# Up products over both halves of the tokens at once, the first up pieces taken token by token, and a regrouped sliding attention

**Profiler page.** One profiled execution on the slowest core, in us unless ns is written; L12 is line 12 of the kernel. 1 busy time (PEld: TensorE's weight loads), 2 busy tenths in 40 slices (PEclk: granted clock), 3 DMA queues, 4 the chain that ended last, 5 costly groups with the idle time before them and its releaser, 6 DMA issues. The chain is left out here.

```text
span 1593.2 us, 19830 instructions
## 1 busy us (share of the span) xinstructions
PE 1423.5 (89%) x6631; PEld 1017.4 (64%) x6631; DVE 1002.8 (63%) x1887; ACT 697.5 (44%) x1328; POOL 862.7 (54%) x809
## 2 busy tenths in 40 slices
PE   7999989777777888888779998999999988999998
PEld 6777954333333333333336877799988777899987
DVE  4895896666666666666543658456754695457643
ACT  5545524333222333222324553555645634656544
POOL 2331777777777777777763322257525340656514
PEclk9999999999999988888999999999999999999999
DMA  9295799999999999999998412467566431556560
GB/s 317 73 169 188 252 369 409 409 409 410 410 410 410 409 409 409 410 410 410 409 408 300 133 53 69 117 185 207 162 215 212 161 116 43 157 160 184 185 218 27
DMA packets 216880, 414.77 MB, mean 260 GB/s; under 512 B 13194, under 2 KB 117106, under 8 KB 216818
## 3 DMA queue, kind: packets, MB, share of 16 engines
q0 software_dynamic: 73728, 268.47, 42.6%
q1 hardware_dynamic: 142946, 145.46, 29.8%
q10 hardware_dynamic: 144, 0.04, 0.0%
HBM read 409.73 MB, written 4.19 MB: 260 GB/s over the span
## 5 line engine op out<-in xcount | busy, mean ns | idle before, releaser
L2221 PE MATMUL ps<-expert_rows,proj 128*128 128x512 f32 x1024 | 510.1, 657 | 113.1 <-DMA expert_rows<-in_peer_v,route_idx 112.5
L2221 PEld LDWEIGHTS ps<-expert_rows,proj 128*128 128x128 f32 x1024 | 210.3, 210 | 412.3 <-issue 375.0
L1548 DVE CUSTOM_DVE_ANT_0 expert_rows<-expert_rows,ps 128x1024 f32<-128x1024 f32 x240 | 290.3, 1211 | 217.3 <-DMA expert_rows<-in_peer_u,route_idx 216.9
L569 POOL TENSOR_TENSOR weights_lo<-weights_raw,weights_hi 128x512 fp32r<-128x512 f32 x140 | 184.8, 1357 | 381.0 <-ACT weights_hi L415 342.9
L639 POOL DMA_INDIRECT expert_rows<-in_peer_u,route_idx x256 | 248.3, 970 | 91.8 <-issue 78.4
L620 POOL DMA_INDIRECT expert_rows<-in_peer_v,route_idx x256 | 246.3, 962 | 78.1 <-issue 72.0
L1952 PE MATMUL ps<-x_normT_hi,weights_hi 128*128 128x256 f32 x816 | 231.5, 284 | 3.0 <-DVE x_normT_lo L1205 2.0
L1954 PE MATMUL ps<-x_normT_hi,weights_lo 128*128 128x256 f32 x816 | 230.9, 283 | 0.0
L1953 PE MATMUL ps<-x_normT_lo,weights_hi 128*128 128x256 f32 x816 | 230.9, 283 | 0.0
L415 ACT CAST weights_hi<-weights_raw 128x2048 fp32r<-128x2048 f32 x90 | 169.6, 1917 | 95.7 <-PE ps L1954 66.7
L905 ACT ACTIVATE proj<-proj 128x4 f32<-128x4 f32 x64 | 13.1, 205 | 399.1 <-DVE proj L1548 399.0
(11 more groups left out here) (318 smaller groups left out, 2034.4 us busy)
## 6 DMA issues: line engine op xcount, KB each, us to landing
weights_raw<-in_ffn_up SPq DMA_DIRECT2D x88, 512.0 KB, 5.0
weights_raw<-in_ffn_down SPq DMA_DIRECT2D x22, 1024.0 KB, 5.1
weights_raw<-in_ab_w_in SPq DMA_DIRECT2D x14, 1024.0 KB, 5.6
weights_raw<-in_w_in SPq DMA_DIRECT2D x12, 1024.0 KB, 7.8
weights_raw<-in_ple_gate SPq DMA_DIRECT2D x8, 1024.0 KB, 6.2
weights_raw<-in_c_w_in SPq DMA_DIRECT2D x6, 1024.0 KB, 5.5
weights_raw<-in_w_out SPq DMA_DIRECT2D x4, 1024.0 KB, 12.3
weights_raw<-in_peer_w_query SPq DMA_DIRECT2D x4, 1024.0 KB, 11.5
```

What stands on the lines that cost most here:

```text
L569: ins = pool.tensor_tensor(w.lo[:, c], w.raw[:, c], w.hi[:, c].bitcast(F32), ALU.subtract)
L1548: ins = nc.vector.tensor_tensor_reduce(out=rows, in0=rows, in1=tokens, scale=1.0, scalar=0.0, op0=ALU.mult, op1=ALU.add, accum_out=r_dot[: ...
L2221: ins = pe.matmul(PS[:, (J[f"peer_{t}"] + m) % 8, :], DIAG[:, b % 2, k, :], vbuf[n][:, m * BANK:(m + 1) * BANK], start=False, stop=False, ...
```

**Starting point.**

| what | before |
|---|---|
| median of 3 runs (1593.83 to 1595.79) | 1595.4 us |
| profiled execution, its own time | 1595.05 us |
| its span | 1593.2 us |
| TensorE matmul busy | 1423.5 us (89%) |
| VectorE busy | 1002.8 us (63%) |
| GpSimd busy | 862.7 us (54%) |
| ScalarE busy | 697.5 us (44%) |
| mean granted TensorE clock, share of full | 0.957 |

**Task.**

```python
def hgrn2(q, f_pre, i, lb):
    ...
        rel = jnp.where(causal[:, :, None], b[:, :, :, None, :] - b[:, :, None, :, :], -jnp.inf)
        scores = jnp.einsum('bhtk,bhsk,bhtsk->bhts', qc, kc, jnp.exp(rel))
        ...

def sliding_window_attention(q, k, v, sinks, rel_bias):
    ...
        logits = jnp.einsum('bqhgd,bkhd->bhgqk', qn, kn) * scale + bias
        logits = jnp.where(mn, logits, -jnp.inf)
        m = jnp.maximum(jnp.max(logits, axis=-1, keepdims=True), sink)
        e = jnp.exp(logits - m)
        w = e / (jnp.sum(e, axis=-1, keepdims=True) + jnp.exp(sink - m))
        return jnp.einsum('bhgqk,bkhd->bqhgd', w, vn)

def conv_glu_ffn(h, w_up, conv_w, conv_b, w_down):
    u = h @ w_up                       # 1024 -> 2 * 2816
    u = lax.conv_general_dilated(...) + conv_b    # 3 taps along the tokens, per column
    gate, up = jnp.split(u, 2, axis=-1)
    return (jax.nn.silu(gate) * up) @ w_down
```

**Modification.** An up piece now writes two banks, one for each group of 128 columns (gate and up). For each weight block the upper part is multiplied with the upper and the lower tokens in one product of 512 columns, which land side by side in a bank; the product of the lower weights with the upper tokens (256 columns) is added to the first half. ScalarE copies the second half to SBUF, VectorE adds the first half to it, and all three taps read this sum in SBUF. The first two pieces are multiplied token by token instead, with the tokens as the stationary operand: the half for the first token tile stands before and behind the transposes of the norm, and the result is transposed back later. The lower parts of these two pieces are taken by VectorE instead of GpSimd. Three of the recurrence's six levels get their differences from a matmul with a constant matrix and their exponentials straight from PSUM, in tiles of their own. In the sliding attention ScalarE instead of VectorE copies keys and queries out of PSUM, the scores of the first two units follow each other in the middle of the last norm, the sink's arithmetic is shortened by one operation ahead of the exponentials, the second pair of queries is transposed later, and GpSimd's splits of the output weights wait for later steps. Counts of `spin` change with that.

```diff
+        X_BOTH = place("x_normT", [P, O_B + 2048 + KC * S - O_T], O_T, F32R)
+        XHI = X_BOTH[:, 0:KC * S].rearrange("p (c t) -> p c t", c=KC)
+        UP_TOKENS = XN[:, 0, :]
         XN_PLE = place("x_norm_ple", [P, TT, D], O_SCR)
-        XLO = place("x_normT_lo", [P, KC, S], O_B + 2048, F32R)
+        XLO = X_BOTH[:, O_B + 2048 - O_T:].rearrange("p (c t) -> p c t", c=KC)
...
+        def up_parts(j0, q):
+
+            b, o = (j0 + 2 * q) % 8, UP_SUM[:, q, :].rearrange("p (g t) -> p g t", g=2)
+            if b < 7:
+                return [(o, PS[:, b:b + 2, :])]
+            return [(o[:, g:g + 1, :], PS[:, (b + g) % 8:(b + g) % 8 + 1, :]) for g in range(2)]
 
...
                 if l == 0:
                     for p in range(0, 4, 2):
                         split("c", p)
-                    pool.wait_ge(sem("queries_ready"), 2 * TT)
-                    for p in range(4):
+                    pool.wait_ge(sem("att_max"), TT + 1)
+                    split("cout", 0)
+                    pool.wait_ge(evac_done, END["sw_O0"])
+                    split("cout", 1)
+                    for p in range(2, 4):
+                        pool.wait_ge(sem("att_max"), TT + 1 + p)
                         split("cout", p)
...
+                def up_copy(n):
+                    p, t = n % 2, n // 2
+                    act.wait_ge(sem("up_tokens_done"), 4 * l + n + 1)
+                    act.copy(UP_TOKENS[:, (2 * p + t) * S:(2 * p + t + 1) * S],
+                             PS[:, (j0 + 2 + 4 * t + p) % 8, 0:S]).then_inc(sem("up_copied"), 1)
+
+                up_copy(0)
+                split(f"up{l}", 2)
+                up_copy(1)
+                up_copy(2)
+                split(f"up{l}", 3)
+                up_copy(3)
 
...
                 def step(i, tiles, more):
 
                     def silu(q):
-                        act.wait_ge(evac_done, i * RING + (j0 + q + 1))
+                        act.wait_ge(sem("conv_done"), i * RING + (FT * l + q + 1))
                         nc.scalar.activation(CT[:, q, 0:S], CT[:, q, 0:S], ACT.Silu).then_inc(sem("silu_done"), 1)
 
                     for q in range(tiles):
-                        act.wait_ge(pe_done, i * RING + (j0 + q + 1))
-                        for g in range(2):
-                            ins = nc.scalar.activation(CT[:, q, g * S:(g + 1) * S], PS[:, (j0 + q) % 8, g * S:(g + 1) * S], ACT.Identity,
-                                                       bias=CONV[:, l, bass.ds(i * RING + (3 * 2 * FT + g * FT + q), 1)],
-                                                       scale=CONV[:, l, bass.ds(i * RING + (2 * 2 * FT + g * FT + q), 1)])
-                        ins.then_inc(sem("tap2_done"), 1)
+                        if more is None or i:
+                            act.wait_ge(sem("hidden_ready"), i * RING + (FT * l + q + 1 - RING))
+                        act.wait_ge(pe_done, i * 2 * RING + (j0 + 2 * q + 2))
+                        if more is not None and i == 0 and q < 2:
+                            for o, b in up_parts(j0, q):
+                                ins = act.copy(o, b[:, :, 0:S])
+                            ins.then_inc(evac_done, 2)
+                        else:
+                            for o, b in up_parts(j0, q):
+                                ins = act.copy(o, b[:, :, S:2 * S])
+                            ins.then_inc(sem("low_copied"), 1)
                         if more is None:
                             w = pieces[f"up{l}", q]
                             act.wait_ge(raw_loaded[w.h], i * 32 + (w.landed + 32))
                             act.copy(w.hi[:, :], w.raw[:, :]).then_inc(hi_ready[w.h], 1)
                         else:
                             split(*more[q])
+                        act.wait_ge(evac_done, i * 2 * RING + (j0 + 2 * q + 2))
+                        for g in range(2):
+                            ins = nc.scalar.activation(CT[:, q, g * S:(g + 1) * S], UP_SUM[:, q, g * S:(g + 1) * S], ACT.Identity,
+                                                       bias=CONV[:, l, bass.ds(i * RING + (3 * 2 * FT + g * FT + q), 1)],
+                                                       scale=CONV[:, l, bass.ds(i * RING + (2 * 2 * FT + g * FT + q), 1)])
+                        ins.then_inc(sem("tap2_done"), 1)
                         if q:
                             silu(q - 1)
                     silu(tiles - 1)
 
-                    act.wait_ge(sem("hidden_ready"), i * RING + (FT * l + tiles))
-
-                with act.Fori(0, UP_BODIES - 1) as i:
+                ring = [(f"up{l}", n) for n in range(FT)] + [(f"down{l}", n) for n in range(FP)]
+                step(0, RING, ring[RING:])
+                with act.Fori(1, UP_BODIES - 1) as i:
                     step(i, RING, None)
-                ring = [(f"up{l}", n) for n in range(FT)] + [(f"down{l}", n) for n in range(FP)]
                 step(UP_BODIES - 1, RING, ring[RING * UP_BODIES:])
...
+            def window_key_pairs(j):
+                for m in range(2):
+                    act.wait_ge(pe_done, j + m + 1)
+                    act.wait_ge(evac_done, j + m)
+                    for par in range(2):
+                        d = KZT[:, 4 * m:4 * m + 4, :].rearrange("p (c h) t -> p c h t", h=2)[:, :, par, :]
+                        ins = nc.scalar.activation(d, PS[:, (j + m) % 8, :].rearrange("p (c t) -> p c t", c=2), ACT.Copy,
+                                                   scale=const("head_rows")[:, par:par + 1])
+                    ins.then_inc(evac_done, 1)
+
...
+                window_root(2, t)
             for p in range(4, 6):
                 split("c", p)
-            window_roots(0)
+            window_root(0, 0)
+            window_key_pairs(J["sw_K"])
+            window_root(0, 1)
+            window_columns(J["sw_Q0"], 2, QT[:, 0:4])
+            window_root(1, 0)
             for p in halves(0):
                 split("cout", p)
-            window_roots(1)
-            for p in halves(1):
-                split("cout", p)
-            for u in range(SW_UNITS):
+            window_root(1, 1)
+            exp_unit(0, sink=True)
+            split("cout", 2)
+            weights_out(J["sw_P0"], 0, 0)
+            exp_unit(1, sink=True)
+            window_columns(J["sw_Q1"], 2, QT[:, 4:8])
+            weights_out(J["sw_P1"], 1, 1)
+            split("cout", 3)
+            for u in range(2, SW_UNITS):
                 exp_unit(u % 2, sink=True)
                 weights_out(J[f"sw_P{u}"], u % 2, u)
             x_hi(J["mix2"], jobs=(0, 1))
...
-            def residual_norm(k, name, behind=None):
+            def residual_norm(k, name, behind=None, last=None):
...
+                if last:
+                    split_lo(v, *last)
...
+                if sink is None:
+                    step(nc.vector.tensor_scalar(st[:, 8:16], st[:, 8:16], -1.0, None, ALU.mult), "att_max")
+                else:
+                    step(nc.vector.scalar_tensor_tensor(out=st[:, 8:16], in0=st[:, 8:16], scalar=-1.0, in1=NEG_SINK[:, sink],
+                                                        op0=ALU.mult, op1=ALU.min), "att_max")
+                    step(nc.vector.tensor_tensor(st[:, 0:8], SINK[:, sink], st[:, 8:16], ALU.add), "sink_ready")
...
             def operands(n):
 
                 L, _, e, qv, kv = level(n)
-                v.wait_ge(sem("h_relexp"), 2 * n + 2)
+                if n < 3:
+                    v.wait_ge(sem("h_relexp"), 2 * n + 2)
+                else:
+                    v.wait_ge(evac_done, END[f"hg_R{n}"])
                 step(nc.vector.tensor_tensor(e[:, :, L:2 * L], e[:, :, L:2 * L], qv[:, :, L:2 * L], ALU.mult), "h_lev", False)
...
             operands(0)
             operands(1)
             mask_level(0)
-            relative(3)
             operands(2)
             mask_level(1)
-            relative(4)
             operands(3)
             mask_level(2)
-            relative(5)
             hg_states()
             operands(4)
             mask_level(3)
...
                 def conv(i, tiles, more):
                     for q in range(tiles):
+                        if more is None or i or q >= 2:
+                            v.wait_ge(sem("low_copied"), i * RING + ((FT - 2) * l + q - 1))
+                            for o, b in up_parts(j0, q):
+                                ins = nc.vector.tensor_tensor(o, b[:, :, 0:S], o, ALU.add)
+                            ins.then_inc(evac_done, 2)
+                        if more is None:
+                            w = pieces[f"up{l}", (q - 1) % RING]
+                            v.wait_ge(hi_ready[w.h], i + (w.count + (1 if q else 0)))
+                            nc.vector.tensor_tensor(w.lo[:, :], w.raw[:, :], w.hi[:, :].bitcast(F32),
+                                                    ALU.subtract).then_inc(lo_ready[w.h], 1)
+                        elif i or q:
```

(180 more changed lines are left out.)

44 lines of the change are left out of this document (22 added, 22 removed), and 5 rows, old and new, of the table PLAN.

**Predicted.** TensorE was taken to set the pace in both up stages. Joined products 8.6, first pieces 8.8, SBUF taps -4, recurrence 3 and sliding attention 10 sum to 26.4 us, hence 1569 us, range 1556 to 1584 us.

**Effect.** Change in run time: -0.28%.

The changed kernel takes 1590.7 us in the median of 12 runs, against 1595.2 us for the kernel before in the same sessions: ratio 0.9972, 95% interval 0.9961 to 0.9982. That is 4.5 us faster, where 26.4 us had been forecast. The profiled execution is the longest of the twelve (1597.0 us, span 1595.2 us). In it the granted clock fell in three places where it stayed up in the trace of the last experiment, which runs the same instructions there: behind the recurrence (2.9 us), in the down products (1.6 us) and in the middle of the sliding attention (1.3 us). Stages are therefore compared one by one.

The account below looks back on a forecast made before the run.

Parts of the forecast that it names:

- the sliding attention: Sliding attention: key and query copies leave DVE, first two units' scores run back to back, GpSimd's splits come later; 10 us.
- Products: Up stages: joining two 256-column products cuts a triple from 0.36 to about 0.347 us; 4.3 us per layer.
- The collision: Up stages: operations with two SBUF inputs exclude each other; split, taps and GpSimd's operations need about 6.1 us per piece.
- four pieces of buffering: Up stages: buffering should absorb most of the excess over TensorE's 5.55 us per piece; 2 us per layer charged.
- the join: Up stages: joined products gain 4.3 us per layer, with 2 us per layer charged for taps now reading SBUF.
- The first two pieces token by token: Head of each up stage: 48 products move into the gap before it, less split and turning back; 4.4 us per layer.
- The recurrence's levels: Recurrence: the levels lose three DVE subtractions of 1.22 us on DVE's path; 3 us.
- The forecast's way to the other side: Buffering doesn't help, up pieces take 6.5 us or more, sliding attention's gain is lost to ScalarE; 1602 us, slower 0.05.

Follow-up runs that it names:

- the last experiment: Changed kernel plus ten unread filler products on TensorE ahead of the last unit's value products in the sliding attention: 1587.05 us, ratio 0.9948 to the kernel before.

**Why the prediction was wrong.**

The direction was right, the size was not: 26.4 us were forecast, 4.5 us were measured. The main cause is that the joined products made VectorE the slowest engine of both up stages. They write the upper and the lower tokens' share side by side, so ScalarE and VectorE have to bring them together in SBUF, and the taps of the convolution, which VectorE adds up, then read two operands from SBUF. Such taps and the three products by which GpSimd makes the hidden values hold each other up: the taps' mean rose from 0.476 to 0.734 us, a piece from 5.76 us (TensorE) to 5.9 us (VectorE). With GpSimd's products left out (ScalarE then writes the silu of the gate half alone as hidden values) the taps fell to 0.479 us and the kernel took 1572.1 us; with the join alone undone (three products of 256 columns again, the taps out of PSUM) it took 1582.7 us; as changed, it took 1590.7 us. The second miss is the sliding attention, forecast at 10 us and measured at 1.0 us.

The Trainium skill states this rule on its page "SBUF — State Buffer", section "Who interferes with whom": "A DVE instruction with two SBUF inputs contends with a GpSimd instruction that reads SBUF". The traces agree: with one operand in PSUM the taps stay between 0.465 and 0.485 us under GpSimd's full work, with both in SBUF they range from 0.469 to 0.974 us.

Point by point:

- **Products.** A triple of 256-column products was to fall from 0.36 to 0.347 us, 4.3 us per layer. That holds wherever TensorE sets the pace: with GpSimd's products out, a layer's norm, up and down stages take 189.3 us, with the join undone 193.5 us, 4.2 us apart.
- **The collision, and this is the step that failed.** The forecast named it: taps with two SBUF operands and GpSimd's products exclude each other, so that VectorE's weight split, the taps and those products need 6.1 us per piece against TensorE's 5.55 us. Then it let four pieces of buffering absorb most of the difference and charged 2 us per layer. The mechanism was right, and the absorption failed. The 20 pieces from the third on took 119.1 us against 112.0 us with GpSimd silent, and TensorE waited another 1.9 us for PSUM banks at the start of the down products: 9.0 us per layer, or 14 us more over two layers than was charged. VectorE's split of a piece comes after the sum of the piece three earlier, so TensorE can be only about two pieces ahead, and the lag that is left when the loop ends is paid at its end. So the join, forecast as 2.3 us per layer better, is 4.0 us per layer worse by the times (1590.7 less 1582.7 us, over two layers) and 4.8 us by the second layer's norm, up and down stages (198.3 against 193.5 us).
- **The size of the collision.** That 6.1 us lies near the 5.9 us measured is partly luck. The durations read one by one are 2.28 us for the split, 1.87 us for the taps out of PSUM and 0.73 us for each of GpSimd's three products, 6.3 us together, and VectorE's new sum of 0.74 us was left out: 7.1 us in all, if nothing overlapped. Some of it did: beside GpSimd's products the taps took 3.14 us, not 1.87 + 2.19 = 4.06 us.
- **A wait that the forecast did not have.** TensorE's four waits among the 20 pieces (5.0 us) each come right behind one of VectorE's for ScalarE, 1.0 to 1.4 us at the end of a loop body of four pieces. With GpSimd silent VectorE had enough time left that this wait cost nothing; beside the collision it had not. How much of the 9.0 us would go if only this order were changed is not shown: no run changed it.
- **The first two pieces token by token.** Forecast 4.4 us per layer. With the join undone and these pieces as changed the kernel took 1582.7 us, with both up stages as before 1592.3 us: 9.6 us, 4.8 us per layer. This held.
- **The recurrence's levels.** Forecast 3 us. In three traces of experiments that leave this section as changed, it falls from 77.4 to 73.8 us. In two others, the changed kernel's own among them, it takes 76.7 us: in the changed kernel's trace the granted clock was 0.64 over 10 us of the recurrence's output products, against 1.00 in a trace of the faster kind, and 2.9 us of the gain were taken back.
- **The sliding attention.** Forecast 10 us. Measured 1.0 us in the changed kernel's trace (93.0 to 92.0 us), and 5.6 us (93.0 to 87.4 us) in the trace of a kernel with ten more filler products there, which nobody reads. Of the 4.6 us between them 3.2 us are the filler's: without it TensorE waited 2.46 us ahead of the last unit's values and ran at the lower level (1.2 GHz) for some 10 us after it. The other 1.3 us come from a fall of the clock ahead of that place, which some traces have and others have not. About 4.4 us had been over-counted even so. The first scores reach VectorE 47.6 us after the section's start, against 48.9 us before, because on TensorE the last projection tile (6.1 us in the changed kernel's trace) still stands between the queries' transposes and the scores, and VectorE waits 3.5 us for it; lifting VectorE's copies could not bring them forward by more.

By the runs, then: the first pieces give 9.6 us, recurrence and sliding attention 4.6 us (1596.9 to 1592.3 us with both up stages as before), and the join takes 8.0 us. That is 6.2 us and not 4.5 us, as the kernel before took 1596.9 us in the session of these runs and 1595.2 us beside the changed kernel. By ratios to the kernel before the join takes 11.2 us, more than the first pieces give. So the up stages as a whole are worth next to nothing, within 2 us either way, and what is left of the gain comes from the other two sections. The forecast's way to the other side, that buffering doesn't help, was right in kind; it put a piece at 6.5 us, and the sliding attention's loss down to ScalarE's added work and not to the clock.

What stays open: why the clock falls behind the recurrence, and in the middle of the sliding attention, in some executions and not in others with the same instructions there. No run changed those stretches alone.

**What to carry to other kernels.**

Before an operand moves from PSUM to SBUF, look at what GpSimd does at that moment. VectorE's operations with two SBUF operands and GpSimd's products largely add up (1.87 and 2.19 us alone, 3.14 us of VectorE's time together here), and their sum per piece, not each one's busy share, is to be held against the slowest engine. A loop that goes from TensorE-bound to VectorE-bound pays the difference again and again, since buffers shift a lag but do not remove it (119.1 against 112.0 us for 20 pieces here). Look then at the ends of the loop body too: a wait there that cost nothing while the engine had time left now shows in full. When waits get shorter or are moved, see whether one now stands in a stretch of small products: 4.5 us of products that nobody reads, put into such a wait, brought 3.7 us here.

**What the runs showed of the hardware.**

- Where TensorE sets the pace, products of 512 and 256 columns follow each other after 0.23 and 0.12 us; joining two of 256 columns saves 0.013 us each (a triple took 0.347 us instead of 0.36 us), so 640 joined products are worth some 8.4 us (4.2 us per layer).
- The granted clock can stand at half for some 10 us behind a wait of TensorE of 2.5 us in a stretch of small products (128x64, 128x128): 32 value products took 6.84 us there and 3.68 us at the full clock, when filler stood in the wait. The fall came in all four traces without that filler. A wait of some 2.7 us earlier in the same section was followed by a fall in the changed kernel's trace (transposes of 1.97 us) and by none in two others (1.09 us).
- VectorE's operations of 8 columns took 1.2 us while GpSimd was splitting weights, and 0.17 us when the splits came later (1300.63 us in the trace after). That fits the same collision; no run changed it alone.
